# First expert's rows gathered in two parts: eight tiles by DMA, the last tile by matmuls from SBUF

### What is the reference?

```python
ht = rmsnorm(h, norm_ffn).reshape(T, 1024)
lc = ht @ w_coarse + b_coarse              # 4 groups
p_grp, grp = top_k(softmax(lc), 1)
lf = (ht @ w_fine[grp]) + b_fine[grp]      # 8 experts of the group
topv, topi = top_k(softmax(lf), 2)
weights = p_grp * topv / sum(topv)
for e in range(32):                        # rows of the tokens that chose e
    y[e] = (silu(x[e] @ w_gate[e]) * (x[e] @ w_up[e])) @ w_down[e]
h = h + sum of each token's two expert rows, weighted
y = rmsnorm(h, norm_final)
```

### Which lines change?

The table now holds token number + 1, so 0 means an empty slot. After eight tiles VectorE derives the indices of expert 0's rows from it (`first`; an empty slot gets an index beyond the bound, and its row stays zero), and GpSimd gathers them into a zeroed `xe[0]`. The last tile's rows are stored by ScalarE's queue. VectorE builds `own`, the one-hot matrix of the last tile's tokens in expert 0's slots. TensorE adds the gathered rows and `nrow` times `own` in PSUM, in place of the transposes of `turn_x(0)`, ahead of the last `enlist`. The first half of expert 0's up projection comes ahead of the turn of expert 1's rows, and weight halves 2 and 3 are split behind `x_low(0)`.

```diff
@@ -1985,6 +1989,7 @@
             pool.wait_ge(merged, 3 * STEPS)
             nc.gpsimd.iota(ioti[:, :], [[1, P]], base=0, channel_multiplier=0)
             nc.gpsimd.iota(tok[:, :], [[P, NT]], base=0, channel_multiplier=1)
+            nc.gpsimd.iota(tokn[:, :], [[P, NT]], base=1, channel_multiplier=1)
             nc.gpsimd.memset(zfill[:, :], 0)
             nc.gpsimd.memset(oh[:, :, :, :], 0.0)
             nc.gpsimd.memset(ohs[:, :], 0.0)
@@ -1996,25 +2001,29 @@
             nc.gpsimd.memset(lgc[:, :], -3e38)
             pool.drain()
             nc.gpsimd.tensor_copy(iot[:, :], ioti[:, :])
-            nc.gpsimd.tensor_copy(tokf[:, :], tok[:, :])
+            nc.gpsimd.tensor_copy(tokf[:, :], tokn[:, :])
             pool.drain()
             pool.sem_inc(consts, 1)
+            nc.gpsimd.memset(xe[0][:, :], 0.0).then_inc(zeroed, 1)
             pool.dma_start(slot_tok.rearrange("(p a) one -> p (a one)", p=P), zfill[:, :]).then_inc(filled, 16)
-            for t in range(NT):
-                r = rows_of(t)
+            for t in range(FULL):
                 pool.wait_ge(ndone, t + 1)
-                pool.dma_start(htd[t * P:t * P + r, :], nrow[t % 2][0:r, :]).then_inc(kept[t % 2], 16)
-            pool.wait_ge(kept[0], 16 * 5)
+                pool.dma_start(htd[t * P:t * P + P, :], nrow[t % 2][:, :]).then_inc(kept[t % 2], 16)
+            for u in range(2):
+                pool.wait_ge(kept[u], 16 * 4)
+            pool.wait_ge(zeroed, 1)
+            pool.wait_ge(begun, 1)
+            pool.indirect_dma_start(xe[0][:, :], None, htd[0:SEQ, :], bass.IndirectOffsetOnAxis(ap=first[:, :], axis=0),
+                                    bounds_check=SEQ - 1, oob_is_err=False).then_inc(fetched[0], 16)
+            pool.wait_ge(lastkept, 16)
             pool.wait_ge(kept[1], 16 * 4)
             pool.wait_ge(filled, 16)
             pool.wait_ge(named, 1)
-            for n in range(NE):
+            for n in range(1, NE):
                 if n >= 2:
                     pool.wait_ge(xturned, 2 * n - 2)
                 pool.indirect_dma_start(xe[n % 2][:, :], None, htd,
                                         bass.IndirectOffsetOnAxis(ap=toks[:, n:n + 1], axis=0)).then_inc(fetched[n % 2], 16)
-                if n == 0:
-                    pool.sem_inc(asked, 1)
             pool.wait_ge(xturned, 2 * NE)
             pool.wait_ge(found, 1)
             pool.wait_ge(s0, 16 * (LATE // P // 2))
@@ -2194,13 +2203,24 @@
             route(FULL, 4, KC)
             keep(9)
             count(FULL)
-            keep(5)
+
+            def chunk(rows, kk):
+                return rows.rearrange("p (c k) -> p k c", k=KC)[:, kk, :]
+
+            pe.wait_ge(fetched[0], 16)
+            for kk in range(KC):
+                nc.tensor.matmul([A0, A1][kk // 4][:, kk % 4 * P:(kk % 4 + 1) * P], chunk(xe[0][:, :], kk), ident[:, :],
+                                 start=(kk % 4 == 0), stop=False, skip_group_check=True)
+            pe.wait_ge(ndone, NT)
+            pe.wait_ge(matched, 1)
+            for kk in range(KC):
+                last = nc.tensor.matmul([A0, A1][kk // 4][:, kk % 4 * P:(kk % 4 + 1) * P], chunk(nrow[0][0:DEC, :], kk),
+                                        own[0:DEC, :], start=False, stop=True, skip_group_check=True)
+                if kk % 4 == 3:
+                    last.then_inc(xturned, 1)
             enlist(FULL)
             pe.wait_ge(taken, NT)
             nc.tensor.matmul(OB[:, 0:NE], ones[:, :], ohs[:, :], start=True, stop=True).then_inc(counted, 1)
-            keep(16)
-            pe.wait_ge(kept[0], 16 * 5)
-            keep(12)
 
             def turn_x(n):
                 pe.wait_ge(fetched[n % 2], 16 * (n // 2) + 16)
@@ -2213,10 +2233,10 @@
                                                    xe[n % 2][:, :].rearrange("p (c k) -> p k c", k=KC)[:, kk, :], ident[:, :])
                     last.then_inc(xturned, 1)
 
-            def up(n, kind, bank):
+            def up(n, kind, bank, parts=(0, 1)):
                 if n:
                     pe.wait_ge(silued if kind == "g" else multiplied, n)
-                for h in range(2):
+                for h in parts:
                     q = place[kind, n, h]
                     pe.wait_ge(xlow, 2 * n + 1 + h)
                     pe.wait_ge(lowed, q + 1)
@@ -2256,11 +2276,11 @@
                             last.then_inc(lefthalf, 1)
                     last.then_inc(used, 1)
 
-            turn_x(0)
-            keep(4)
+            keep(8)
             up(0, "g", PA)
+            up(0, "u", PB, [0])
             turn_x(1)
-            up(0, "u", PB)
+            up(0, "u", PB, [1])
             for n in range(1, NE):
                 up(n, "g", PA)
                 turn_h(n - 1)
@@ -2401,6 +2421,8 @@
                 act.drain()
                 act.wait_ge(gained, 2)
                 nc.scalar.activation(nrow[0][R, :], nrow[0][R, :], ACT.Copy, scale=rms[R, FULL:NT]).then_inc(ndone, 1)
+                act.wait_ge(ndone, NT)
+                act.dma_start(htd[SEQ:T, :], nrow[0][R, :]).then_inc(lastkept, 16)
 
             def n_copy(n):
                 rows = rows_of(n)
@@ -2704,6 +2726,21 @@
                 if n >= 2:
                     ve.wait_ge(listed, n - 1)
                 nc.vector.tensor_scalar(tokoh[n % 2][R, :, :], oh[R, :, n, :], tokf[R, n:n + 1], None, ALU.mult)
+
+            def first_rows():
+                ve.wait_ge(listed, FULL)
+                nc.vector.tensor_scalar(vac[:, :], TB[:, 0:1], 0.0, float(1 << 20), ALU.is_equal, ALU.mult)
+                ve.drain()
+                nc.vector.scalar_tensor_tensor(out=first[:, :], in0=TB[:, 0:1], scalar=-1.0, in1=vac[:, :],
+                                               op0=ALU.add, op1=ALU.add).then_inc(begun, 1)
+
+            def match_own():
+                R, two = slice(0, DEC), which[FULL % 2]
+                ve.drain()
+                nc.vector.tensor_scalar(own[R, :], two[R, 0, :], oh[R, 0, FULL, 0:1], None, ALU.mult)
+                ve.drain()
+                nc.vector.scalar_tensor_tensor(out=own[R, :], in0=two[R, 1, :], scalar=oh[R, 1, FULL, 0:1], in1=own[R, :],
+                                               op0=ALU.mult, op1=ALU.add).then_inc(matched, 1)
 
             def take(n):
                 R, rows = slice(0, rows_of(n)), rows_of(n)
@@ -2780,15 +2817,14 @@
             last_gain(0)
             take(FULL - 1)
             residual(FULL, 1)
+            first_rows()
             last_copy()
             last_gain(1)
             choose(FULL)
             take(FULL)
+            match_own()
             ve.wait_ge(listed, NT)
-            nc.vector.tensor_copy(toks[:, :], TB[:, 0:NE]).then_inc(named, 1)
-            ve.wait_ge(asked, 1)
-            split_low(2)
-            split_low(3)
+            nc.vector.tensor_scalar(toks[:, :], TB[:, 0:NE], -1.0, 0.0, ALU.add, ALU.max).then_inc(named, 1)
 
             def x_low(n):
                 for q in range(2):
@@ -2877,6 +2913,8 @@
                 nc.vector.tensor_copy(lidx[:, :], lgd[:, :, 2]).then_inc(found, 1)
 
             x_low(0)
+            split_low(2)
+            split_low(3)
             for n in range(NE + 1):
                 q0 = place["g", n, 0] if n < NE else place["d", NE - 1, 0]
                 if n < NE:
```

More of the change, by code:

```diff
@@ L1788, in build @@
     cmp = at("cmp", [P, OVER, NE], F32, f + 3552)
-    assert f + 3552 + 4 * OVER * NE <= CON
+    tokn = at("tokn", [P, NT], I32, f + 3552 + 4 * OVER * NE)
+    vac = at("vac", [P, 1], F32, f + 3616 + 4 * OVER * NE)
+    first = at("first", [P, 1], I32, f + 3648 + 4 * OVER * NE)
+    assert f + 3680 + 4 * OVER * NE <= CON
     which = [at("which", [P, 2, P], F32, OS + 49152 + 1024 * i) for i in range(2)]
     tokoh = [at("tokoh", [P, 2, NE], F32, OS + 51200 + 256 * i) for i in range(2)]
+    own = at("own", [P, P], F32, OS + 51712)
     wgd = io["w_e_gate"][0, :, :, :].rearrange("e (p k) n -> e p k n", p=P)
@@ L1814, in build @@
     e0 = OS + 49152
-    xe = [at("xe", [P, D], F32, e0 + 4096 * i) for i in range(2)]
+    xe = [at("xe", [P, D], F32, e0 + 4096 - 4096 * i) for i in range(2)]
     xeh = [at("xeh", [P, KC, P], F32R, e0 + 8192 + 4096 * i) for i in range(2)]
@@ L1862, in build @@
         router_in, gain_in, wo_high, wo_low, x0, x1, thigh, tlow, mixed, hdone, sq_done, rooted, ndone, hturned, ncopied, \
-            logged, picked, ranked, taken, placed, listed, filled, consts, kept0, kept1, expd, counted, found, again, halved, offset, gained, lastcopied, asked = sems(
+            logged, picked, ranked, taken, placed, listed, filled, consts, kept0, kept1, expd, counted, found, again, halved, offset, gained, lastcopied, begun, matched, zeroed, lastkept = sems(
                 ctx, "rt", "router_in gain_in wo_high wo_low x0 x1 thigh tlow mixed hdone sq_done rooted ndone hturned ncopied "
                 "logged picked ranked taken placed listed filled consts kept0 kept1 expd counted found again halved offset "
```

(2 more changed lines are left out.)

### Where does the old version spend its time?

One profiled execution on the slowest core, in us unless ns is written; L12 is line 12 of the kernel. 1 busy time (PEld: TensorE's weight loads), 2 busy tenths in 40 slices (PEclk: granted clock), 3 DMA queues, 4 the chain that ended last, 5 costly groups with the idle time before them and its releaser, 6 DMA issues.

```text
span 1803.1 us, 25543 instructions
## 1 busy us (share of the span) xinstructions
PE 1757.2 (97%) x10346; PEld 1560.3 (87%) x10346; DVE 1045.4 (58%) x1303; ACT 861.3 (48%) x1093; POOL 123.7 (7%) x139
## 2 busy tenths in 40 slices
PE   9999999999999999999999999989999999999995
PEld 7888888989898899999999988878888888888872
DVE  5347764432354431322234255678989999898965
ACT  4235555232543421211122223268787888888863
POOL 0010000000000010000000000010001001000024
PEclk9999999999999999999999999989999999999997
DMA  5241111111122132222221231289999999999987
GB/s 192 83 120 31 31 33 37 36 52 47 27 82 71 50 90 71 77 71 76 71 100 52 87 132 71 85 334 402 419 411 416 415 408 414 415 417 416 413 291 262
DMA packets 140762, 329.42 MB, mean 183 GB/s; under 512 B 15978, under 2 KB 92646, under 8 KB 115941
## 3 DMA queue, kind: packets, MB, share of 16 engines
q1 hardware_dynamic: 123764, 272.25, 40.8%
q0 software_dynamic: 12128, 38.74, 5.8%
q10 hardware_dynamic: 4752, 16.78, 2.3%
HBM read 290.09 MB, written 39.87 MB: 183 GB/s over the span
## 4 chain that ended last, share of the span: by engine, by line
PE 62%; DMA 1%; DVE 1%; issue 0%; DVEq 0%; ACT 0%; ACTq 0%; POOLq 0%
PE banks L72 8%; PE banks L70 8%; PE banks L71 8%; PE banks L2228 6%; PE banks L2226 6%; PE banks L2227 6%; PE banks L2254 3%; PE banks L2252 3%; PE banks L2253 3%; PE banks L2105 2%; PE banks L2107 2%; PE banks L2106 2%; PE banks L2212 2%; PE banks L2236 1%; PE banks L2135 1%; DMA yb<-expert_rows,sidx 0%
## 5 line engine op out<-in xcount | busy, mean ns | idle before, releaser
L2725 DVE TENSOR_TENSOR low<-raw,hig 128x2048 fp32r<-128x2048 f32 x192 | 431.8, 2285 | 57.9 <-ACT hig L2427 55.8
L2427 ACT ACTIVATE hig<-raw 128x2048 fp32r<-128x2048 f32 x192 | 359.6, 1915 | 27.2 <-ACT ye L2500 14.5
L2226 PE MATMUL banks<-hig,xel 128*128 128x512 f32 x512 | 202.9, 396 | 0.0
L2228 PE MATMUL banks<-hig,xeh 128*128 128x512 f32 x512 | 200.1, 391 | 0.0
L2227 PE MATMUL banks<-low,xeh 128*128 128x512 f32 x512 | 199.6, 390 | 0.0
L70 PE MATMUL banks<-xhi,glo 128*128 128x384 f32 (+1 forms) x552 | 180.0, 326 | 1.9 <-PEq L65 1.9
L72 PE MATMUL banks<-xhi,ghi 128*128 128x384 f32 (+1 forms) x552 | 180.0, 326 | 0.0
L71 PE MATMUL banks<-xlo,ghi 128*128 128x384 f32 (+1 forms) x552 | 179.9, 326 | 0.0
L70 PE MATMUL gproj<-xhi,glo 128*128 128x384 f32 (+1 forms) x384 | 130.1, 339 | 0.0
L72 PE MATMUL gproj<-xhi,ghi 128*128 128x384 f32 (+1 forms) x384 | 125.3, 326 | 0.0
L71 PE MATMUL gproj<-xlo,ghi 128*128 128x384 f32 (+1 forms) x384 | 125.2, 326 | 0.0
(11 more groups left out here) (484 smaller groups left out, 3508.4 us busy)
## 6 DMA issues: line engine op xcount, KB each, us to landing
raw<-in_w_e_gate_dram SPq DMA_DIRECT2D x64, 1024.0 KB, 8.1
raw<-in_w_e_up_dram SPq DMA_DIRECT2D x64, 1024.0 KB, 8.6
raw<-in_w_e_down_dram SPq DMA_DIRECT2D x64, 1024.0 KB, 7.8
graw<-in_w_in_dram SPq DMA_DIRECT2D x39, 512.0 KB, 3.8
expert_rows<-ye ACTq DMA_DIRECT2D x31, 512.0 KB, 8.3
xt<-in_x_prompt_dram SPq DMA_DIRECT2D x16, 512.0 KB, 3.7
expert_rows<-nil POOLq DMA_DIRECT2D x16, 512.0 KB, 4.0
braw<-in_w_branch_dram SPq DMA_DIRECT2D x24, 256.0 KB, 3.0
```

Of the source, the lines that this page charges most:

```text
L2226: nc.tensor.matmul(bank[:, :], xel[n % 2][:, kk, :], wh[:, k, :], start=(kk == 0), stop=False)
L2228: last = nc.tensor.matmul(bank[:, :], xeh[n % 2][:, kk, :], wh[:, k, :], start=False, stop=(kk == KC - 1))
L2427: nc.scalar.activation(hig[q % HI][:, :], raw[q % RAW][:, :], ACT.Copy).then_inc(high, 1)
L2725: nc.vector.tensor_tensor(low[q % RAW][:, :], raw[q % RAW][:, :], hig[q % HI][:, :].bitcast(F32), ALU.subtract).then_inc(lowed, 1)
```

### How long did it take before?

| | before |
|---|---|
| time, median of 3 runs | 1809.26 us |
| span of the profiled execution | 1803.1 us |
| mean granted TensorE clock | 0.991 |
| TensorE busy | 1757.2 us (97%) |
| VectorE busy | 1045.4 us (58%) |
| ScalarE busy | 861.3 us (48%) |
| GpSimd busy | 123.7 us (7%) |
| memory traffic | 329.42 MB, mean 183 GB/s |

### Did it help?

New time over old: 1.0020, so close to no change.

The kernel became slower, not faster: 1810.22 us against 1806.72 us (medians of 16 runs each, taken side by side), a ratio of 1.0020 with an interval of 1.0013 to 1.0027, or 3.5 us. Forecast was a gain of 4.5 us.

What follows compares the result with a forecast made beforehand. TensorE's gapless expert matmuls were taken to set the end; gate matmuls starting 5.0 us earlier, less 0.5 us for the clock, gave 1809.3 - 4.5 = 1804.8 us, between 1802.3 and 1808.2 us.

Steps and rivals of the forecast that it cites:

- What sets the end: Expert loop: TensorE's matmuls run without a gap, 17.76 us an expert; an earlier first expert moves the end by as much.
- The named way to a slower kernel: Expert loop: DMA engines can't follow the earlier start, 0.3 us more per expert, 1814.4 us; chance of over 0.2% slower 0.05.
- a gather of 10 us: Early gather of expert 0's rows: at this length, about 2 us of gain would be left.
- The price of the added matmuls: Turn of expert 0's rows: 16 matmuls of 128 columns at 0.206 us each, 3.3 us.
- Where the work stands: Behind the rows' landing at about 1176.7 us: all 16 matmuls, to 1180.0 us, then the last listing, 1.1 us.
- The gather: Expert 0's rows, ahead of TensorE's turn: starts at about 1169.2 us, takes 7.5 us, rows in at about 1176.7 us.
- The prediction's reading of the kernel before: Gather before the change: took 6.2 us under the same weight loads.
- The sum: Start of the first expert's gate matmuls: about 1182.4 us and not 1187.37 us, 5.0 us earlier.
- The clock: TensorE idles from 1174.2 us until the rows land; 0.5 us of the gain left for the granted clock.

### Why was the prediction wrong?

The change let TensorE start on the first of 32 experts from eight tiles gathered early, and added the last tile's rows by matmuls with a one-hot matrix. It was forecast to bring the first expert's matmuls forward by 5.0 us and the end by 4.5 us. They came 2.4 us later, and the kernel took 3.5 us more (ratio 1.0020, interval 1.0013 to 1.0027).

**What sets the end.** The prediction said that TensorE paces the expert loop and that any shift of its start moves the end by as much. That held: the period was 17.76 us before and 17.75 us after, and no wait for weights appeared. The named way to a slower kernel, DMA engines that can't follow an earlier start, played no part. The other danger named, a gather of 10 us, came near (9.02 us), but by the prediction's own count it leaves a gain and so doesn't explain a loss.

**The price of the added matmuls: the step that failed.** It said that 16 matmuls of 128 columns cost 0.206 us each, the pace of the transposes of the identity at the low clock, or 3.3 us in all. They took 8.2 us. This is the main cause of the loss: with the 16 matmuls replaced by the eight transposes that stood there before, and the last tile's part left out, the kernel took 1802.35 us against 1806.23 us of before, a gain of 3.9 us. Two things were missed. A matmul of fp32 rows is two instructions in the trace (x16 for eight), a transpose of the same rows is one: with only the gathered rows turned by transposes, eight chunks took 1.98 us where eight matmuls took 4.09 us. And the rows are read as weights with a step of eight elements, every eighth column of `xe` and `nrow`, at 0.256 us an instruction whatever the granted clock: 4.17 us at 1.00 and 4.18 us at 0.50 for the eight matmuls with the last tile. With contiguous chunks in their place these took 2.05 us at the full clock. By size, as an estimate from these rows: the doubled number of instructions is 3.3 us of the 4.9 us missed (16 more at 0.206 us), and the slower pace 1.6 us (32 times 0.05 us).

On the first of the two, the Trainium skill says, in "TensorE: Matmul & The Clock Gate", section "Terms", that the transpose mode of trn2 makes fp32 four times faster. The trace agrees in the direction, but the factor depends on the clock: for rows read with this step it is 2.1 at the low clock (4.09 to 1.98 us), and 4.6 at the full one, where eight chunks took 4.08 us as matmuls (in the kernel with 20 transposes of the identity put into TensorE's idle time) and an expert's eight transposes took 0.88 us. On the second, "SBUF — State Buffer" of the Trainium skill, section "Door 1: The DMA port swizzle", says that consecutive accesses get full bandwidth while they hit the same line of 16 bytes, or four fp32 values, and that each one that crosses to a new line pays. By that rule a step of eight values pays at each element. For the matmuls the trace agrees, with weight loads of 332 ns with the step and 188 ns without, both at the full clock or nearly throughout at it. For the transposes it doesn't: with the same step and at the full clock they took 0.11 us each, with weight loads of 188 ns. So why the step costs a plain matmul so much is left open.

**Where the work stands.** The prediction put the 16 matmuls behind the rows' landing and counted them in full, as the program has it. But the eight with the last tile don't need the gather. With them and the last listing moved ahead of the wait for it, and nothing else changed, the kernel took 1805.85 us against 1806.95 us of before (0.9987, 0.9977 to 0.9997); TensorE had idled 4.4 us there. Of what this order saves on the changed kernel, 2.9 us stand ahead of the first gate matmul, and 1.5 us are gate matmuls that ran at the full clock in the profiled execution.

**The gather.** It was forecast to start at 1169.2 us and take 7.5 us. Counted from the last tile's second turn it started 0.6 us later than that, and it took 9.02 us: 2.2 us more in all, with rounding. The direction of the reason was right, five 1 MB weight loads beside it: with these held until the rows had landed the gather took 4.62 us, and the kernel 1805.18 us against 1806.23 us. The prediction's reading of the kernel before was wrong, though: it took the 6.16 us as measured under the same loads. In fact none of that gather's bytes moved in its first 3.2 us, while SyncE's queue moved 1.25 MB, and it then had the engines nearly to itself (0.02 MB of loads beside it). Starting it earlier put it beside 3.20 MB of loads, and there it took longer for half the rows (0.26 MB, where 128 rows of 4 KB are 0.52 MB). The Trainium skill, in "DMA: Bandwidth & Descriptors", section "Queues, rings and completion order", says that each DMA engine goes round the queues that have work for it, packet by packet. The run with the loads held agrees: the gather's time halves when SyncE's queue is empty.

**The sum.** Forecast for the first gate matmul was 1182.4 us; on the same count it came at 1189.74 us (1191.19 less 1.45). The 7.3 us between are 4.9 us of matmuls, 2.2 us of gather, and 0.2 us in the steps behind them. This is nearly the whole way from the forecast gain of 4.5 us to the measured loss of 3.5 us; the rest is the clock's 0.2 us beyond what was set aside, and 0.5 us that lie within the interval.

**The clock.** The 0.5 us set aside for it were about right. The first gate matmuls ran at the low clock seven times after and three times before, and from the first gate matmul to the last down matmul the kernel after took 0.73 us more (568.75 against 568.02 us). Two of the changed kernels (contiguous chunks, and the last tile's part first) had all gate matmuls at the full clock and took 567.3 us there, so the most that it could give back in this part is 1.5 us. It isn't the main cause: with the old turns and without the last tile's part, four gate matmuls ran at the low clock and TensorE idled 4.65 us, and the kernel was still faster than before. Filling that idle time in the changed kernel with 20 transposes of the identity gave nothing back: 1811.21 us against 1806.23 us of before.

### What carries over to other kernels?

Price a new TensorE instruction by a row of its own kind: type, transpose or matmul, and how its weights are read; a transpose of the identity gives no price for a matmul of fp32 rows of the same shape. When a wait is moved forward, look at what else uses the memory at the new moment, and put the work that doesn't need the awaited data ahead of the wait. Here the early gather was worth 3.9 us with the old turns and without the last tile's part, and the way in which the last tile was patched in cost more than that. Whether it pays with the last tile's part placed first and the loads held together was not tried.

### What did the runs show of the hardware?

- In plain matmuls, fp32 rows read as weights with a step of eight elements cost about 0.26 us an instruction of 128 columns at either clock level (4.17 and 4.18 us over 16); read contiguously they cost 0.128 us (2.05 over 16) at the full level and 0.224 us (3.58 over 16) nearly throughout at the low one. A full clock buys nothing for the former.
- Transposes of rows with the same step took 0.25 us each at a granted clock of 0.50 (1.98 over 8) and 0.11 us at 1.00 (0.88 over 8): they do follow the clock. At the low clock one of them costs about as much as one of the two instructions of a matmul.
- An indirect gather of 64 rows of 4 KB took 4.62 us with only a store of 256 KB beside it, and 9.02 us in the midst of the weight loads. One of 128 rows took 6.16 us; its bytes moved in the last 2.9 us, when the loads were through.
- A stretch in which TensorE was busy without a pause didn't keep the clock up: with 20 transposes of the identity put into its idle time it was busy from 1175 us on, at the full clock from 1181 to 1187 us, and at 0.50 again from 1188 to 1193 us.
